# A mixture-of-experts layer on one core: block 0 in front of the expert loop, and first weight halves two experts ahead

## The diff under test

Five parts. (1) VectorE makes the flag that tells whether block 0 is wide by itself, behind the block selection and ahead of the tables, and TensorE's and ScalarE's part of block 0's gather waits for that flag alone. (2) TensorE does all of block 0 ahead of the loop, which now begins with block 1; VectorE turns block 0's rows before it works out the gate weights. (3) The first halves of expert j + 2 are issued behind the down weights of expert j, on a wait for the first half of expert j's matmuls; before, they were issued behind the down weights of expert j + 1. (4) The 12 fillers ahead of block 0 are split into 4, 4, 2 and 3 at other waits. (5) At the end the second 128 tokens are squared in three pieces, summed, scaled and stored in three pieces, and ScalarE issues one Sqrt ahead of the last wait. New semaphores are left out of the diff.

```diff
@@ -64,6 +64,7 @@
     MAX_BLOCKS = NE + 2 * T // WIDE
     SCATTER = [(t, c) for t in range(TT) for c in (0, 2, 1, 3)]
     SCATTER_BANK = [1, 2, 3, 0, 5, 6, 7, 1]
+    OUT_COLS = [slice(0, D // 2), slice(D // 2, 3 * D // 4), slice(3 * D // 4, D)]
     assert (TT, KD, CC, H, FH, DH, DV, NE, QF) == (2, 16, 4, 4, 4, P, 2 * P, 32, 4)
@@ -492,25 +499,25 @@
             with sp.Fori(1, loads) as j:
                 e = sp.value_load(tables[0:1, bass.ds(j + L_EXPERT, 1)], min_val=1, max_val=NE - 1)
                 blocks = sp.value_load(tables[0:1, bass.ds(j + L_BLOCKS, 1)], min_val=1, max_val=MAX_BLOCKS)
-                with sp.If(j > 2):
-
-                    earlier = sp.value_load(tables[0:1, bass.ds(j + (L_BLOCKS - 1), 1)], min_val=1,
-                                            max_val=MAX_BLOCKS)
-                    with sp.If(j % 2 > 0):
-                        sp.wait_ge(gu_half, earlier)
-                        load_first_half(e, 1)
-                    with sp.Else():
-                        sp.wait_ge(gu_half, earlier)
-                        load_first_half(e, 0)
                 sp.wait_ge(gu_done, blocks)
                 load_second_half(e)
                 sp.wait_ge(down_done, blocks)
                 load_down(e)
-            for n in range(2 * TT):
-                t, cols = n // 2, slice(n % 2 * D // 2, (n % 2 + 1) * D // 2)
+
+                with sp.If(j + 2 < loads):
+                    following = sp.value_load(tables[0:1, bass.ds(j + (L_EXPERT + 2), 1)], min_val=1, max_val=NE - 1)
+                    used = sp.value_load(tables[0:1, bass.ds(j + (L_BLOCKS + 1), 1)], min_val=1, max_val=MAX_BLOCKS)
+                    with sp.If(j % 2 > 0):
+                        sp.wait_ge(gu_half, used)
+                        load_first_half(following, 1)
+                    with sp.Else():
+                        sp.wait_ge(gu_half, used)
+                        load_first_half(following, 0)
+            stores = [(0, slice(0, D // 2)), (0, slice(D // 2, D))] + [(1, cols) for cols in OUT_COLS]
+            for n, (t, cols) in enumerate(stores):
                 sp.wait_ge(out_made, n + 1)
                 sp.dma_start(out_v[:, t, cols], y[:, t, cols]).then_inc(out_stored, 16)
-            sp.wait_ge(out_stored, 16 * 2 * TT)
+            sp.wait_ge(out_stored, 16 * len(stores))
         @block.gpsimd
@@ -794,13 +801,14 @@
                     ins = nc.scalar.activation(o_sb[:, g * COLS:(g + 1) * COLS], bank[6 + g][:, :], ACT.Copy)
                 ins.then_inc(down_read, 1)
-            act.wait_ge(tables_made, 1)
-            blocks = act.value_load(tables[0:1, N_BLOCKS:N_BLOCKS + 1], min_val=3, max_val=MAX_BLOCKS)
-            first_wide = act.value_load(tables[0:1, B_WIDE:B_WIDE + 1], min_val=0, max_val=1)
+            act.wait_ge(first_made, 1)
+            first_wide = act.value_load(first_block[0:1, 0:1], min_val=0, max_val=1)
             with act.If(first_wide > 0):
                 read_rows(0, WIDE)
             with act.Else():
                 read_rows(0, NARROW)
+            act.wait_ge(tables_made, 1)
+            blocks = act.value_load(tables[0:1, N_BLOCKS:N_BLOCKS + 1], min_val=3, max_val=MAX_BLOCKS)
             with act.Fori(0, blocks) as n:
                 nc.scalar.activation(junk[:, 0:1], ones[:, 0:1], ACT.Silu).then_inc(silu_loaded, 1)
@@ -821,13 +829,24 @@
                     silu_and_down(n, NARROW)
             act.wait_ge(consts_made, 2)
-            for t in range(TT):
-                act.wait_ge(y_added, 8 * blocks + 4 * (t + 1))
-                nc.scalar.activation(mixT[:, 8 * t:8 * t + 8, :].rearrange("p a b -> p (a b)"), y[:, t, :],
-                                     ACT.Square, accum_out=ss3[:, t:t + 1]).then_inc(sumsq3, 1)
-                act.wait_ge(sumsq3, t + 1)
-                nc.scalar.activation(rt3[:, t:t + 1], ss3[:, t:t + 1], ACT.Sqrt, scale=1.0 / D,
-                                     bias=eps[:, 0:1]).then_inc(root3, 1)
+            nc.scalar.activation(junk[:, 1:2], eps[:, 0:1], ACT.Sqrt)
+
+            pieces = [(0, range(4), 4), (1, (0, 2), 6), (1, (1,), 7), (1, (3,), 8)]
+            for n, (t, cs, adds) in enumerate(pieces):
+                act.wait_ge(y_added, 8 * blocks + adds)
+                c0, step = cs[0], cs[1] - cs[0] if len(cs) > 1 else 1
+                chunks = slice(c0, cs[-1] + 1, step)
+                src = y[:, t, :].rearrange("p (c d) -> p c d", d=COLS)[:, chunks, :]
+                dst = mixT[:, 8 * t:8 * t + 8, :].rearrange("p a b -> p (a b)").rearrange("p (c d) -> p c d",
+                                                                                         d=COLS)[:, chunks, :]
+                nc.scalar.activation(dst, src, ACT.Square, accum_out=ss3[:, n:n + 1]).then_inc(sumsq3, 1)
+                if n == 0:
+                    act.wait_ge(sumsq3, 1)
+                    nc.scalar.activation(rt3[:, 0:1], ss3[:, 0:1], ACT.Sqrt, scale=1.0 / D,
+                                         bias=eps[:, 0:1]).then_inc(root3, 1)
+            act.wait_ge(summed3, 1)
+            nc.scalar.activation(rt3[:, 1:2], ss3[:, 4:5], ACT.Sqrt, scale=1.0 / D,
+                                 bias=eps[:, 0:1]).then_inc(root3, 1)
         @block.vector
@@ -1164,6 +1183,8 @@
                                         ALU.add))
             link(V.tensor_scalar(order, order, order_from, None, ALU.is_gt))
             V.tensor_copy(per_expert[:, 3:4], bank[1][0:NE, 2 * NE:2 * NE + 1])
+            V.tensor_scalar(first_f, bank[1][0:1, 2 * NE:2 * NE + 1], float(NARROW), None,
+                            ALU.is_gt).then_inc(first_begun, 1)
             link(V.tensor_reduce(per_expert[:, 1:2], marks, AX_X, ALU.add))
             link(V.tensor_tensor(per_expert[:, 1:2], per_expert[:, 1:2], before[0:NE, 3:4], ALU.max))
             V.tensor_scalar(per_expert[:, 2:3], per_expert[:, 1:2], 1.0, None, ALU.min).then_inc(blocks_counted, 1)
@@ -1184,6 +1205,8 @@
             for t in range(TT):
                 ins = V.tensor_scalar(sel[:, t, :], count[:, 0:WIDE], rank[:, t * NE:t * NE + 1], None, ALU.is_equal)
             ins.then_inc(sel_made, 1)
+            dve.wait_ge(first_begun, 1)
+            V.tensor_copy(first_block, first_f).then_inc(first_made, 1)
             dve.wait_ge(tables_summed, 1)
             V.tensor_copy(tables_f[:, N_BLOCKS:N_LOADS + 1], bank[1][0:1, P + 3 * NT:P + 3 * NT + 2])
             V.tensor_copy(tables_f[:, B_TOKENS:B_TOKENS + MB],
@@ -1200,23 +1223,6 @@
             link(V.tensor_scalar(wide_f, wide_f, float(NARROW), None, ALU.is_gt))
             V.tensor_copy(tables, tables_f).then_inc(tables_made, 1)
-
-            dve.wait_ge(r_exp, 3)
-            V.reciprocal(gprob, gsum)
-            link(V.tensor_scalar(eden, eexp, 1.0, None, ALU.add))
-            link(V.reciprocal(erec, eden))
...
-            for t in range(TT):
-                ins = V.tensor_tensor(comb_v[:, t], goh[:, t, :].unsqueeze(2).to_broadcast([P, NG, EPG]),
-                                      e_wsum[:, t, :].unsqueeze(1).to_broadcast([P, NG, EPG]), ALU.mult)
-            link(ins)
             def column(base, e, t):
                 return base[:, bass.ds(e + t * NE, 1)]
@@ -1251,13 +1257,33 @@
             dve.wait_ge(tables_made, 1)
             blocks = dve.value_load(tables[0:1, N_BLOCKS:N_BLOCKS + 1], min_val=3, max_val=MAX_BLOCKS)
-            first_wide = dve.value_load(tables[0:1, B_WIDE:B_WIDE + 1], min_val=0, max_val=1)
+            dve.wait_ge(first_made, 1)
+            first_wide = dve.value_load(first_block[0:1, 0:1], min_val=0, max_val=1)
+            with dve.If(first_wide > 0):
+                turned_rows(0, WIDE)
+            with dve.Else():
+                turned_rows(0, NARROW)
+
+            dve.wait_ge(r_exp, 3)
+            V.reciprocal(gprob, gsum)
+            link(V.tensor_scalar(eden, eexp, 1.0, None, ALU.add))
...
+            for t in range(TT):
+                ins = V.tensor_tensor(comb_v[:, t], goh[:, t, :].unsqueeze(2).to_broadcast([P, NG, EPG]),
+                                      e_wsum[:, t, :].unsqueeze(1).to_broadcast([P, NG, EPG]), ALU.mult)
+            link(ins)
             firsts = [[base[:, t * NE:t * NE + 1] for t in range(TT)] for base in (rank, comb)]
             with dve.If(first_wide > 0):
-                turned_rows(0, WIDE)
                 weighted(WIDE, count[:, 0:WIDE], *firsts)
             with dve.Else():
-                turned_rows(0, NARROW)
                 weighted(NARROW, count[:, 0:NARROW], *firsts)
             with dve.Fori(0, blocks) as n:
                 e = dve.value_load(tables[0:1, bass.ds(n + (B_EXPERT + 1), 1)], min_val=0, max_val=NE - 1)
@@ -1285,15 +1311,21 @@
                     cols = y[:, t, c * COLS:(c + 1) * COLS]
                     V.tensor_tensor(cols, bank[SCATTER_BANK[s]][:, :], cols, ALU.add).then_inc(y_added, 1)
-            for t in range(TT):
-                dve.wait_ge(root3, t + 1)
```

(159 more changed lines are left out.)

## The program it belongs to

```python
def hier_moe(x, wg, bg, we, be, w_gate, w_up, w_down):      # 4 groups of 8 experts, each 2048 -> 512 -> 2048
    ...
    grp = g_top_i[:, 0]                                     # the best group of a token
    e_logits = (jnp.einsum('td,gde->tge', t, we) + be).astype(jnp.float32)
    e_sel = jnp.take_along_axis(e_logits, grp[:, None, None], axis=1)[:, 0]
    top_v, top_i = lax.top_k(e_sel, TOP_K_INNER)            # two experts in it
    gate = g_top_v * jax.nn.softmax(top_v, axis=-1)
    ...
    for gi in range(N_GROUPS):
        h = jax.nn.silu(jnp.einsum('td,edf->tef', t, w_gate[gi])) * jnp.einsum('td,edf->tef', t, w_up[gi])
        y = y + jnp.einsum('tef,efd->td', h * combine[:, gi, :, None], w_down[gi])
    return y.reshape(B, S, D)
...
        x = x + hier_moe(rmsnorm(x, norm2_g[l]), ...)
    return rmsnorm(x, final_norm_g)
```

## Where the time went without the edit

| | us |
|---|---|
| time, median of 3 (lowest, highest) | 1293.84 (1291.77, 1297.17) |
| the profiled execution's own time | 1291.49 |
| its span in the profile | 1289.7 |
| PE busy | 1066.1 (83%) |
| DVE busy | 488.3 (38%) |
| ACT busy | 284.6 (22%) |
| HBM read over the span | 446.25 MB, mean 348 GB/s |

### Its profile

The page is one execution under the profiler, slowest core; times in us unless marked ns, Lnnn a source line. Parts: engine busy times, 40 slices in busy tenths (PEclk is TensorE's granted clock), DMA queues, the critical chain, the costliest instruction groups (busy, mean ns, idle before and its releaser), DMA issues.

```text
span 1289.7 us, 21621 instructions
## 1 busy us (share of the span) xinstructions
PE 1066.1 (83%) x8162; PEld 625.6 (49%) x8163; DVE 488.3 (38%) x848; ACT 284.6 (22%) x350; POOL 35.1 (3%) x68
## 2 busy tenths in 40 slices
PE   9999999999997787777688888767667788876774
PEld 8999888878875333233233233223223333322331
DVE  5545799875535223222222222232222222232223
ACT  5334455354512111111111111111111111111112
POOL 1202030000000000000000000000000000000000
PEclk9999999999998998787889999887878799997878
DMA  8547534535577799999999999999999999999995
GB/s 327 185 158 198 196 131 145 182 131 205 187 293 327 316 430 428 428 430 430 428 428 429 430 428 428 429 430 429 427 430 429 429 427 430 429 429 428 429 430 215
DMA packets 59355, 448.74 MB, mean 348 GB/s; under 512 B 4094, under 2 KB 4224, under 8 KB 35648
## 3 DMA queue, kind: packets, MB, share of 16 engines
q1 hardware_dynamic: 58320, 446.71, 83.9%
q0 software_dynamic: 720, 0.60, 0.5%
q10 hardware_dynamic: 288, 1.06, 0.2%
HBM read 446.25 MB, written 2.10 MB: 348 GB/s over the span
## 4 chain that ended last, share of the span: by engine, by line
PE 47%; DMA 41%; DVE 6%; issue 3%; ACT 1%; SPq 1%; DVEq 0%; ACTq 0%
DMA wbuf<-in_ffn_w_up 35%; PE bank L1672 16%; PE bank L1458 7%; PE bank L1337 6%; PE bank L1419 4%; PE bank L1705 3%; DMA arena<-in_ffn_w_up 3%; PE bank L1391 2%; PE bank L1717 2%; DMA wbuf<-in_ffn_w_down 2%; DVE w_split L869 2%; PE bank L1653 2%; DMA wbuf<-in_w_in 2%; PE bank L1368 1%; DVE arena L887 1%
## 5 line engine op out<-in xcount | busy, mean ns | idle before, releaser
L1672 PE MATMUL bank<-wbuf,arena 128*32 128x256 f32 (+1 forms) x2656 | 249.0, 508 | 126.5 <-DMA wbuf<-in_ffn_w_up 112.3
L1672 PEld LDWEIGHTS bank<-wbuf,arena 128*32 128x32 f32 (+1 forms) x2656 | 112.7, 142 | 266.1 <-DMA wbuf<-in_ffn_w_up 130.7
L1286 DVE TENSOR_TENSOR y<-bank,y 128x512 f32<-128x512 f32 x240 | 146.3, 682 | 135.4 <-PE bank L1717 135.4
L1238 DVE TENSOR_TENSOR arena<-bank,arena 128x128 f32<-128x128 f32 (+1 forms) x30 | 9.4, 314 | 492.8 <-ACT arena L789 492.8
L869 DVE TENSOR_TENSOR w_split<-wbuf,w_split 128x4096 fp32r<-128x4096 f32 x29 | 128.3, 4422 | 77.9 <-ACT w_split L638 77.9
L638 ACT ACTIVATE w_split<-wbuf 128x4096 fp32r<-128x4096 f32 x29 | 105.2, 3627 | 146.3 <-DMA wbuf<-in_w_in 118.3
L784 ACT ACTIVATE arena<-bank 128x256 f32<-128x256 f32 (+1 forms) x30 | 12.6, 420 | 549.8 <-PE bank L1672 549.8
L1705 PE MATMUL bank<-wbuf,arena 128*32 128x512 f32 (+1 forms) x960 | 126.7, 595 | 0.9 <-DMA wbuf<-in_ffn_w_down 0.9
L1672 PE MATMUL bank<-hT,arena 128*32 128x256 f32 (+1 forms) x432 | 86.9, 516 | 35.8 <-DMA arena<-in_ffn_w_up 25.6
L1717 PE MATMUL bank<-arena 32*128 32x512 f32 (+1 forms) x480 | 93.4, 615 | 26.6 <-ACT arena L794 26.6
L1672 PE MATMUL bank<-arena 128*32 128x256 f32 (+1 forms) x432 | 86.8, 515 | 0.0
(11 more groups left out here) (336 smaller groups left out, 980.1 us busy)
## 6 DMA issues: line engine op xcount, KB each, us to landing
wbuf<-in_ffn_w_down SPq DMA_DIRECT2D x60, 2048.0 KB, 21.7
wbuf<-in_ffn_w_gate SPq DMA_DIRECT2D x45, 2048.0 KB, 18.2
wbuf<-in_ffn_w_up SPq DMA_DIRECT2D x45, 2048.0 KB, 22.7
wbuf<-in_w_in SPq DMA_DIRECT2D x21, 2048.0 KB, 7.5
hT<-in_ffn_w_gate SPq DMA_DIRECT2D x15, 2048.0 KB, 26.6
arena<-in_ffn_w_up SPq DMA_DIRECT2D x15, 2048.0 KB, 31.0
wbuf<-in_w_out SPq DMA_DIRECT2D x8, 2048.0 KB, 7.9
y<-in_x SPq DMA_DIRECT2D x4, 1024.0 KB, 8.6
```

The lines of the kernel that those rows point to most:

```text
L1286: V.tensor_tensor(cols, bank[SCATTER_BANK[s]][:, :], cols, ALU.add).then_inc(y_added, 1)
L1672: ins = mm(bank[4][S * j:S * (j + 1), 0:width], xTe[:, kk * S:(kk + 1) * S], weights[j // (J // 2)][:, a:a + width], start=(kk == 0), stop ...
```

## Expected

Loads were taken to bound the expert loop from about 431 us, so only block 0's start and what follows the last load count: -6.7 + 3.8 - 0.4 = -3.3 us, to 1290.5 us, range 1286 to 1294.5.

## Timing with the edit

The edit hardly moved the run time (+0.18%).

The changed kernel takes 1295.05 us (median of 20 runs, 1293.34 to 1297.5), the kernel before 1293.55 us (median of 20 runs, 1290.38 to 1297.17). The ratio is 1.0018 with a 95% interval of 1.0011 to 1.0024: by the ratio it is slower by some 2.3 us (the medians are 1.5 us apart), where 3.3 us less were forecast. The profiled execution took 1294.37 us, its span is 1292.6 us.

A forecast was written before the change was run, and what follows sets the result against it.

The forecast's parts named there:

- earlier front: Ahead of the expert loop: with a flag ready near 407.6, gather near 410 and block 0 near 414.3, 6.7 us earlier.
- later end by the new order of loads: After the last loads: TensorE ready 23.5 us later, last second halves landing 19.6 us apart; gives back 3.8 us.
- slightly shorter tail: End of kernel, by pieces: VectorE's last products wait one more step, the last store is smaller; -0.4 us.
- What bounds the kernel: Expert loop from about 431 us: bound by loads at 429 GB/s; only block 0's start and what follows the last load count.
- The part on the loop's entry: Between gather and block 0's matmuls: no branch into a loop any more, where 3.10 us of issue stood before.
- The turn: TensorE near the end, from a block's scatter into the next turn of the loop: some 2 to 3 us.
- the two halves: The last block's gate and up matmuls on TensorE: 5 us put down for the first half.
- strongest way to a clear gain: Whole kernel: TensorE keeps up at the end and the front is worth 7 us, giving 1286.5 us; faster had chance 0.17.

## Afterwards

### Why the prediction was wrong

**The outcome.** 3.3 us less was forecast, as the sum of an earlier front (-6.7), a later end by the new order of loads (+3.8) and a slightly shorter tail (-0.4). Measured were 0.11 to 0.24% more, some 2.3 us. The main cause is a jump of TensorE over the skipped wide copy of block 0, which costs 4.76 us right ahead of the gather and which the forecast had not in its sum: with that copy and its branch taken out, and nothing else changed, the kernel took 5.3 us less than the kernel before (ratio 0.9959, 0.9943 to 0.9974). The second cause is the order of the loads, which was forecast: put alone into the kernel before it costs 0.23% (0.12 to 0.34%), 3.0 us; put back in the changed kernel it gave back 0.14%, 1.8 us. With the wide copy taken out and the order put back the kernel is 0.57% faster than before (0.44 to 0.69%), 7.4 us.

**What bounds the kernel: right.** The expert loop streams weights at 428 to 429 GB/s in all seven profiles, so a gain in front of it shifts everything behind it, and only the pause ahead of the stream and the part behind the last load can change the time.

**The front: the step that failed.** It was forecast that with the early flag the gather starts near 410 us and block 0's matmuls 6.7 us earlier, "and no branch into a loop behind it". Counted from the router's first rank matmul, the forecast has the gather 7.4 us on; it was 10.9 us before (413.57 - 402.63) and 12.1 us after (416.65 - 404.54), so it came later, although the flag was ready. The fillers ended 7.3 us on (411.88), as forecast; the 4.76 us behind them are what the sum lacked. It priced the data (flag, fillers, matmuls) and not the code. The gather itself then took 3.68 us and not 2.15. So block 0's gate and up matmuls began 18.0 us on instead of 18.35, 0.35 us earlier and not 6.7: 4.7 of the missing 6.3 us are the jump, 1.6 the slower gather and its turns. That the loads still resumed 1.96 us earlier is luck as far as the forecast goes: the first half of block 0's gate and up matmuls, whose time the forecast left as it was, ran at a higher clock and took 3.7 us instead of 5.3. The part on the loop's entry was right: the 3.10 us of issue ahead of block 0's gate and up matmuls are gone.

Before, the branch ahead of the gather also passed a wide copy, one of 16 matmul and transpose calls in the source; the gather began as soon as 5.4 us of fillers ended, and no packet of instructions landed in them (405 to 413.57 us). After, the wide side holds the whole of block 0, some 110 calls. The same kernel with the two copies swapped has the gather directly behind the fillers and is 5.6 us faster than the changed one. There the jump stood behind block 0, where the stream of loads was full: TensorE stood still for 12.44 us, where with no jump the loop's entry took 2.81 us, and a hole of 2 to 3 us opened in the stream. Why a jump is dearer there than the 4.76 us isn't shown; the full stream is the obvious difference, and no run varies it alone.

The Trainium skill ("Runtime: NRT & Kernel Launch", section "Instruction fetch mechanics") says that a taken branch to a target outside the pages that the sequencer holds forces a DMA fetch of that page before execution goes on. The traces agree as far as they go: a packet of 16 KB or so on an instruction queue (0.02 MB) lands in the 4.76 us, two such packets and a smaller one in the 12.44 us, and none in the same stretch without the wide copy. The rows don't name the engine that a packet is for, and packets also land where TensorE works on, so the swap and the removal show that the skipped copy costs the time; that the time is a fetch of code is inferred.

**A smaller part of the front: the fillers and the clock.** After the change the granted clock was 0.50 (1.2 GHz) from 407 to 419 us. Before, it was 0.54 from 407 to 410 us, 0.50 to 413 us and 0.83 from 413 to 416 us, behind the long run of fillers and into the gather. The second four fillers took 2.01 us and held the tables' matmuls up by 0.56 us (their input was ready at 409.06, they started at 409.62). The idle 4.76 us are not what lowered the clock, since it was low ahead of them, and without the wide copy, with no idle time ahead, a gather took 3.62 and 3.34 us. On the other side block 0's gate and up matmuls took 7.16 us instead of 8.71, since before they began in a stretch at the lower clock (0.62 from 422 to 425 us), behind the 3.10 us of issue. Both belong to the 2 us net.

**The end: mechanism right, size a little high.** The forecast said that with the first halves two experts ahead the last expert's second halves land only 19.6 us behind those of the expert before, while TensorE needs 23.5 us from one second half to the next, so that it, and not the loads, sets the last block. The chain shows that: scatter, 2.27 us of issue and 128 matmuls in one piece. 3.8 us were forecast and 2.8 us lie between the two traces; timed, the order costs 3.0 us put alone into the kernel before and 1.8 us in the changed one. The turn was put at 2 to 3 us and measured 2.27, and the two halves at 10 us and measured 8.38. The new order moves no more bytes per second; it takes 9.8 us of other loads out from between the last two pairs of second halves, where TensorE had used them to work ahead.

**The tail by pieces: -0.4 forecast, +0.07 measured** (16.47 to 16.54 us from ScalarE's copy of the last down products to the end of the span). VectorE waits for the last square before it finishes the second half of the first 128 tokens, so its last product ends only 0.2 us sooner behind that copy (13.08 instead of 13.30 us), and from there to the end of the span 3.5 us pass instead of 3.2, although the last store is smaller.

**What closes and what doesn't.** By the traces -1.96 + 2.8 + 0.07 = +0.9 us; the timed ratio says +2.3 (1.4 to 3.1). In the two profiled executions another 1.9 us lay ahead of the changed code, where executions of all kernels scatter by as much. Whether a part of that comes from the larger program isn't settled. The 2.8 us are not the order's alone: from the resumption of the loads to the last down matmuls 843.3 us passed before and 846.2 us after, but 844.9 us in the changed kernel with the old order, 0.9 us of it because the last 64 gate and up matmuls took 5.90 us instead of 5.01, and 0.7 us because the last second halves landed that much later; for those 0.7 us no run shows a cause. Nor is the worth of the front exact: by the traces the wide copy costs 5.6 us (loads resumed 22.06 us behind the rank matmul with it and 16.44 without, both with the old order), by the ratios 7.9 us (1.0004 against 0.9943), by the medians 6.0. The forecast named as its strongest way to a clear gain a front worth 7 us and a TensorE that keeps up at the end. The kernel without the wide copy and with the old order is that way: its loads resumed 7.2 us sooner than before, and TensorE waits for the last second halves. In none of the four kernels with the new order does it keep up: each runs the last block's 128 gate and up matmuls in one piece.

### What to carry to other kernels

A branch can cost time for the code that it skips: put the copy that runs right behind it, keep the skipped one small, and give the jump a term of its own in the sum wherever work is unrolled twice to get out of a loop. Look as well at what stands behind the copies, since the jump may only have moved there. When a stream of loads sets the time, a load moved earlier moves others closer to the end: write down what the consumer still has to do behind the last three or four loads in either order, because there its own cycle time takes over. And count two traces from a common event ahead of the change, as executions differ by as much as the effect.

### What the runs showed of the hardware

- A jump over about 110 matmul and transpose calls took TensorE 4.76 us while the last weight load was running out, 5.34 us in the changed kernel with the old order of loads, and 12.44 us, the loop's entry included, when it stood in a full stream of weight loads (DMA share 1.02 from 440 to 445 us); loop entry without such a jump took 2.8 us.
- Short groups of fillers did not keep the clock up: with 4, 4 and 2 of them between the small matmuls the granted clock had fallen to 0.50 or nearly by 407 to 409 us all the same. The gather, which began at the lower clock, took 3.1 to 3.7 us in every kernel that had them; with 12 in one run of 5.4 us right ahead of it, the gather took 2.15. Of three kernels in which work followed the fillers without a gap two show the clock higher again from 413 to 416 us (0.85 and 0.98), near the end of the gather, and one shows 0.50 there; with the idle 4.76 us it stayed at 0.50 to 419 us.
- The clock of the last block shows in the time: with the new order its 128 gate and up matmuls took 8.38 us in one profile and 10.02 in another, all of it in the chain, while with the old order the first 64 run while the last loads are still under way.
